# Pooling means as shifted adds, with an unsplit fp32 projection and filler matmuls, at the start of an encoder

**Profiler page.** The page is one execution under the profiler, slowest core; times in us unless marked ns, Lnnn a source line. Parts: engine busy times, 40 slices in busy tenths (PEclk is TensorE's granted clock), DMA queues, the critical chain, the costliest instruction groups (busy, mean ns, idle before and its releaser), DMA issues.

```text
span 1407.8 us, 21754 instructions
## 1 busy us (share of the span) xinstructions
PE 1379.2 (98%) x7543; PEld 1186.9 (84%) x7543; DVE 1132.1 (80%) x1224; ACT 930.2 (66%) x1067; POOL 21.4 (2%) x48
## 2 busy tenths in 40 slices
PE   8999999999999999999999999999999999999997
PEld 6999999999978878887887888788878878887885
DVE  3766664487589889888988988898899889879987
ACT  5645444343477767776776777677687777767775
POOL 2100000000000000000000000000000000000000
PEclk7999999999999999999999999999999999999999
DMA  8555555645479998999899899999989998998990
GB/s 272 193 185 179 181 182 187 210 151 180 152 264 338 373 363 320 360 367 367 319 362 372 318 367 362 363 323 356 370 322 363 359 371 316 361 374 318 361 352 30
DMA packets 205175, 417.44 MB, mean 297 GB/s; under 512 B 7556, under 2 KB 53700, under 8 KB 205140
## 3 DMA queue, kind: packets, MB, share of 16 engines
q1 hardware_dynamic: 204996, 416.44, 82.7%
q10 hardware_dynamic: 144, 0.52, 0.1%
HBM read 415.89 MB, written 1.05 MB: 296 GB/s over the span
## 4 chain that ended last, share of the span: by engine, by line
PE 95%; DVE 2%; ACT 1%; issue 1%; DMA 0%; ACTq 0%; SPq 0%; DVEq 0%
PE ps L1181 22%; PE ps L1180 22%; PE ps L1179 22%; PE ps L969 8%; PE ps L970 8%; PE ps L971 8%; PE ps L1213 2%; PE ps L1159 1%; DVE w_lo L677 1%; PE ps L1003 1%; PE ps L1170 1%; PE ps L1171 1%; ACT w_hi L485 1%; DMA tok<-x 0%; PE ps L1005 0%
## 5 line engine op out<-in xcount | busy, mean ns | idle before, releaser
L677 DVE TENSOR_TENSOR w_lo<-raw,w_hi 128x1024 fp32r<-128x1024 f32 x792 | 917.3, 1217 | 59.2 <-ACT w_hi L485 58.0
L485 ACT ACTIVATE w_hi<-raw 128x1024 fp32r<-128x1024 f32 x792 | 794.3, 1057 | 118.2 <-PE ps L1181 80.0
L1179 PE MATMUL ps<-w_hi,xg_hi 128*128 128x512 f32 x896 | 356.0, 397 | 7.6 <-DVE w_lo L677 6.0
L1181 PE MATMUL ps<-w_hi,xg_lo 128*128 128x512 f32 x896 | 354.9, 396 | 0.0
L1180 PE MATMUL ps<-w_lo,xg_hi 128*128 128x512 f32 x896 | 353.0, 394 | 0.0
L1179 PEld LDWEIGHTS ps<-w_hi,xg_hi 128*128 128x128 f32 x896 | 168.7, 188 | 48.0 <-DVE w_lo L677 9.1
L1180 PEld LDWEIGHTS ps<-w_lo,xg_hi 128*128 128x128 f32 x896 | 168.9, 188 | 38.8
L1181 PEld LDWEIGHTS ps<-w_hi,xg_lo 128*128 128x128 f32 x896 | 168.4, 188 | 37.4
L969 PE MATMUL ps<-n_hi,w_hi 128*128 128x258 f32 x656 | 187.8, 286 | 2.6 <-DVE n_lo L684 2.6
L970 PE MATMUL ps<-n_lo,w_hi 128*128 128x258 f32 x656 | 186.2, 284 | 0.0
L971 PE MATMUL ps<-n_hi,w_lo 128*128 128x258 f32 x656 | 185.9, 283 | 0.0
(11 more groups left out here) (170 smaller groups left out, 979.0 us busy)
## 6 DMA issues: line engine op xcount, KB each, us to landing
raw<-moe_w_gate SPq DMA_DIRECT2D x112, 1024.0 KB, 6.3
raw<-moe_w_up SPq DMA_DIRECT2D x112, 1024.0 KB, 7.3
raw<-moe_w_down SPq DMA_DIRECT2D x112, 1024.0 KB, 7.2
raw<-dense_w_gate SPq DMA_DIRECT2D x14, 1024.0 KB, 5.0
raw<-dense_w_up SPq DMA_DIRECT2D x14, 1024.0 KB, 5.0
raw<-dense_w_down SPq DMA_DIRECT2D x14, 1024.0 KB, 5.0
raw<-conv_w_in SPq DMA_DIRECT2D x12, 1024.0 KB, 5.2
raw<-conv_w_out SPq DMA_DIRECT2D x4, 1024.0 KB, 5.0
```

Source lines behind the costliest of these rows:

```text
L485: nc.scalar.activation(w_hi[:, q % RING, :], raw_sub(q), ACT.Copy).then_inc(hi_done, 1)
L677: nc.vector.tensor_tensor(w_lo[:, q % RING, :], raw_sub(q), w_hi[:, q % RING, :].bitcast(F32), ALU.subtract).then_inc(lo_done, 1)
L1179: mm(o, tok_hi, wh, start=first, stop=False)
L1181: return mm(o, tok_lo, wh, start=False, stop=last_one)
```

**Old kernel.**

- median of 3 runs: 1411.58 us (1410.11 to 1412.3)
- the profiled execution: 1409.55 us, span 1407.8 us
- mean granted TensorE clock: 0.99
- busy: TensorE, VectorE, ScalarE, GpSimd: 98%, 80%, 66%, 2%
- chain that ended last: PE 95%, DVE 2%, ACT 1%, issue 1%
- weight subtract on VectorE, 128x1024 (L677): 1217 ns, 792 times
- weight copy on ScalarE, 128x1024 (L485): 1057 ns, 792 times
- VectorE low half of a chunk, 128x258 (L684), in the chain: 0.48 to 0.67 us

**Computes.**

```python
def rms_norm(x, g):
    y = x * lax.rsqrt(jnp.mean(x * x, axis=-1, keepdims=True) + EPS)
    return y * g

def pool_mixer(h, w_grp, scale):          # 4 groups of 256 channels, windows 2, 4, 8, 16
    cs = jnp.cumsum(h, axis=1)
    pos = jnp.arange(1, T + 1)[:, None]
    for g, w in enumerate(POOL_WINDOWS):
        sl = slice(g * POOL_GROUP, (g + 1) * POOL_GROUP)
        c = cs[..., sl]
        lower = jnp.pad(c, ((0, 0), (w, 0), (0, 0)))[:, :T]
        mean = (c - lower) / jnp.minimum(pos, float(w))
        outs.append(jnp.einsum('btc,cd->btd', mean - h[..., sl], w_grp[g]))
    return jnp.concatenate(outs, axis=-1) * scale

h = concatenate([meta, x])
h = h + pool_mixer(rms_norm(h, pool_norm), pool_w, pool_scale)
h = h + swiglu(rms_norm(h, dense_norm), dense_w_gate, dense_w_up, dense_w_down)
# then the convolution mixer, the expert SwiGLU, and a final rms_norm without the meta tokens
```

**Modification.** The token scales are spread over the partitions as a row: VectorE makes diagonal matrices of them, TensorE multiplies these with ones, and ScalarE copies the row (r_row). The window means are then made from X by shifted adds, VectorE for groups 0 to 2 and GpSimd for group 3. ScalarE applies the gain, and the projection takes the raw weights and pooled_n in fp32, one product in place of three. The first two weight splits (hi(0), lo(0), hi(1), lo(1)) fall away. The 16-row token tile comes first. TensorE runs 8 matmuls of no use before the transposes and 12 behind the row. The reload of ring slot 0 waits for the projection.

```diff
-        tok_n = place("tok_n", A_AL + 512, [P, 3, D], F32)
-
-
-        band = place("band", A_AH, [P, len(WINDOWS) + 1, T], F32)
+
+        tn = place("tn", A_AH, [P, KD, T + 1], F32)
+        sum2 = place("sum2", A_AH + 9216, [P, KD, T], F32)
+        sum8 = place("sum8", A_AH + 18432, [P, 4, T], F32)
+        pooled = place("pooled", A_AL + 4096, [P, KD, NS], F32)
+        sum4 = place("sum4", A_AL + 12544, [P, 6, T], F32)
+        sum16 = place("sum16", A_AL + 19456, [P, 2, NS], F32)
+        r_row = place("r_row", A_AL + 21760, [P, 1, T], F32)
+        diag = place("diag", A_AL + 22848, [P, 3, P], F32)
+        pooled_n = place("pooled_n", A_NH, [P, KD, NS], F32)
...
+            sp.dma_start(tok[0:T - 2 * P, 2, :], x[0, 2 * P - N_META:SEQ, :]).then_inc(tok_in[2], 16)
             sp.dma_start(tok[0:N_META, 0, :], meta_tokens).then_inc(tok_in[0], 16)
             sp.dma_start(tok[N_META:P, 0, :], x[0, 0:P - N_META, :]).then_inc(tok_in[0], 16)
             sp.dma_start(tok[:, 1, :], x[0, P - N_META:2 * P - N_META, :]).then_inc(tok_in[1], 16)
-            sp.dma_start(tok[0:T - 2 * P, 2, :], x[0, 2 * P - N_META:SEQ, :]).then_inc(tok_in[2], 16)
...
                 if g >= RING:
                     sp.wait_ge(lo_done, 2 * (g - RING) + 2)
+                if g == RING:
+                    sp.wait_ge(sub_done, 2)
                 fill(g % RING, src, dst_pat, **sizes)
...
                     if g == RING - 2:
                         sp.wait_ge(tok_turned, 6)
-                        sp.wait_ge(tok_n_act, 1)
-                        sp.wait_ge(tok_n_dve, 2)
+                        sp.wait_ge(tok_squared, 3)
...
-            made = [0]
-
-            def banded(ins):
-                made[0] += 1
-                ins.then_inc(bands, 1)
-
-            wide = len(WINDOWS)
-            windows = WINDOWS + WINDOWS[-1:]
-            for i, w in enumerate(windows):
-                banded(pool.memset(band[:, i, :], 1.0 / w))
-
+            pool.memset(tn[:, :, 0:1], 0.0).then_inc(tn_zero, 1)
+
+            wide = slice(KD - 2, KD)
+            pool.wait_ge(row_copied, 1)
+            pool.wait_ge(x_act, 2)
+            pool.wait_ge(x_dve, 3)
+            pool.tensor_tensor(tn[:, wide, 1:T + 1], X[:, wide, :], r_row[:, :, :].to_broadcast([P, 2, T]), ALU.mult).then_inc(tn_done, 1)
+            pool.wait_ge(tn_done, 1)
+            pool.wait_ge(tn_zero, 1)
+            pool.tensor_tensor(sum2[:, wide, :], tn[:, wide, 1:T + 1], tn[:, wide, 0:T], ALU.add).then_inc(wide_sum, 1)
+            pool.wait_ge(wide_sum, 1)
+            pool.tensor_tensor(sum4[:, 4:6, 2:T], sum2[:, wide, 2:T], sum2[:, wide, 0:T - 2], ALU.add).then_inc(wide_sum, 1)
+            pool.wait_ge(wide_sum, 2)
+            pool.tensor_tensor(sum8[:, 2:4, 6:T], sum4[:, 4:6, 6:T], sum4[:, 4:6, 2:T - 4], ALU.add).then_inc(wide_sum, 1)
+            pool.wait_ge(wide_sum, 3)
             assert WINDOWS[-1] == OLD + 2 and WINDOWS[-2] <= OLD
-            pool.wait_ge(bands, made[0])
-            banded(pool.memset(band[:, wide, OLD:OLD + 1], 1.0 / (OLD + 1)))
-            pool.wait_ge(bands, made[0])
-
-            banded(pool.affine_select(out=band[:, :, :], in_=band[:, :, :], compare_op=ALU.is_ge, fill=0.0, base=0,
-                                      pattern=[[0, wide + 1], [1, T]], channel_multiplier=-1))
-            pool.wait_ge(bands, made[0])
-            for i, w in enumerate(windows):
-
-                banded(pool.affine_select(out=band[:, i, :], in_=band[:, i, :], compare_op=ALU.is_ge, fill=0.0, base=w - 1,
-                                          pattern=[[-1, T]], channel_multiplier=1))
-            pool.wait_ge(bands, made[0])
-            for i, w in enumerate(windows):
-                banded(pool.affine_select(out=band[:, i, :], in_=band[:, i, :], compare_op=ALU.not_equal, fill=1.0 / w - 1.0,
-                                          base=0, pattern=[[1, T]], channel_multiplier=-1))
-            pool.wait_ge(bands, made[0])
-
-            banded(pool.affine_select(out=band[:, wide, OLD:OLD + 1], in_=band[:, wide, OLD:OLD + 1], compare_op=ALU.not_equal,
-                                      fill=1.0 / (OLD + 1) - 1.0, base=OLD, pattern=[[0, 1]], channel_multiplier=-1))
-            assert made[0] == N_BANDS
+            pool.tensor_tensor(sum16[:, :, :], sum8[:, 2:4, OLD:T], sum8[:, 2:4, OLD - 8:T - 8], ALU.add).then_inc(wide_sum, 1)
+            pool.wait_ge(wide_sum, 4)
+            pool.tensor_scalar(sum16[:, :, 0:1], sum16[:, :, 0:1], (OLD + 2) / (OLD + 1), None, ALU.mult).then_inc(wide_sum, 1)
...
+            act.sem_inc(hi_done, 2)
...
-            for a, rows in enumerate((P, P, T - 2 * P)):
+            for n, (a, rows) in enumerate(((2, T - 2 * P), (0, P), (1, P))):
                 act.wait_ge(tok_in[a], 32 if a == 0 else 16)
                 nc.scalar.activation(xn[0:rows, 0:D], tok[0:rows, a, :], ACT.Square,
                                      accum_out=tss[0:rows, a:a + 1]).then_inc(tok_squared, 1)
-                act.wait_ge(tok_squared, a + 1)
+                act.wait_ge(tok_squared, n + 1)
             nc.scalar.activation(tss, tss, ACT.Sqrt, bias=eps, scale=1.0 / D).then_inc(tok_root, 1)
 
-            act.wait_ge(tok_turned, 1)
-            nc.scalar.activation(X[:, 0:4, 0:P], ps[:, 0, :].rearrange("p (k t) -> p k t", k=4), ACT.Copy).then_inc(x_act, 1)
-            act.wait_ge(tok_inverse, 1)
-            nc.scalar.activation(tok_n[:, 0, :], tok[:, 0, :], ACT.Copy, scale=tss[:, 0:1]).then_inc(tok_n_act, 1)
-            act.wait_ge(tok_turned, 3)
+            act.wait_ge(tok_turned, 4)
             nc.scalar.activation(X[:, 0:4, P:2 * P], ps[:, 2, :].rearrange("p (k t) -> p k t", k=4), ACT.Copy).then_inc(x_act, 1)
-            act.wait_ge(tok_turned, 5)
             nc.scalar.activation(X[:, :, 2 * P:T], ps[:, 4, 0:KD * (T - 2 * P)].rearrange("p (k t) -> p k t", k=KD),
                                  ACT.Copy).then_inc(x_act, 1)
-            hi(0)
-            hi(1)
-            act.wait_ge(x_dve, 3)
-            for c in range(KD):
-                act.wait_ge(d_ready, c + 1)
-                nc.scalar.activation(n_hi[:, c, :], ps[:, c, 0:NS], ACT.Copy,
-                                     scale=prm[:, PN + c:PN + c + 1]).then_inc(n_hi_done, 1)
+            act.wait_ge(row_ready, 1)
+            nc.scalar.activation(r_row[:, 0, :], ps[:, 5, 0:T], ACT.Copy).then_inc(row_copied, 1)
             hi(2)
+
+            def normed(g):
+                act.wait_ge(pooled_done, g + 1)
+                for c in (2 * g, 2 * g + 1):
+                    nc.scalar.activation(pooled_n[:, c, :], pooled[:, c, :], ACT.Copy,
+                                         scale=prm[:, PN + c:PN + c + 1]).then_inc(pooled_n_done, 1)
+            act.wait_ge(x_dve, 4)
+            normed(0)
             hi(3)
+            normed(1)
+            hi(4)
+            normed(2)
+            normed(3)
             residual_hi(1, range(4))
-            hi(4)
             residual_hi(1, range(4, KD))
             hi(5)
...
+            dve.sem_inc(lo_done, 2)
...
             dve.wait_ge(tok_turned, 2)
+            nc.vector.tensor_copy(X[:, 0:4, 0:P], ps[:, 0, :].rearrange("p (k t) -> p k t", k=4)).then_inc(x_dve, 1)
+            dve.wait_ge(tok_turned, 3)
             nc.vector.tensor_copy(X[:, 4:8, 0:P], ps[:, 1, :].rearrange("p (k t) -> p k t", k=4)).then_inc(x_dve, 1)
             dve.wait_ge(tok_root, 1)
             nc.vector.reciprocal(tss, tss).then_inc(tok_inverse, 1)
             dve.wait_ge(tok_inverse, 1)
-            nc.vector.tensor_scalar(tok_n[:, 1, :], tok[:, 1, :], tss[:, 1:2], None, ALU.mult).then_inc(tok_n_dve, 1)
-            R = T - 2 * P
-            nc.vector.tensor_scalar(tok_n[0:R, 2, :], tok[0:R, 2, :], tss[0:R, 2:3], None, ALU.mult).then_inc(tok_n_dve, 1)
-            dve.wait_ge(tok_turned, 4)
+            for a in range(3):
+                nc.vector.tensor_scalar(diag[:, a, :], ident[:, :], tss[:, a:a + 1], None, ALU.mult).then_inc(diag_done, 1)
+            dve.wait_ge(tok_turned, 5)
             nc.vector.tensor_copy(X[:, 4:8, P:2 * P], ps[:, 3, :].rearrange("p (k t) -> p k t", k=4)).then_inc(x_dve, 1)
             dve.wait_ge(tok_turned, 6)
             nc.vector.tensor_copy(prm[:, :], ps[:, 6, 0:64]).then_inc(x_dve, 1)
-            dve.wait_ge(x_dve, 3)
-            lo(0)
-            lo(1)
-
-            for c in range(KD):
-                dve.wait_ge(n_hi_done, c + 1)
-                nc.vector.scalar_tensor_tensor(out=n_lo[:, c, :], in0=ps[:, c, 0:NS], scalar=prm[:, PN + c:PN + c + 1],
-                                               in1=n_hi[:, c, :].bitcast(F32), op0=ALU.mult,
-                                               op1=ALU.subtract).then_inc(n_lo_done, 1)
+            dve.wait_ge(row_copied, 1)
+            dve.wait_ge(x_act, 2)
+            dve.wait_ge(x_dve, 4)
+            dve.wait_ge(tn_zero, 1)
+
+            def scaled_tokens(a, b):
```

(99 more changed lines are left out.)

**Predicted.** Behind the first 42 us, unbroken TensorE work sets the end. Residual updates near 23 us plus at most 10.7 put the dense layer at about 34, 8 us earlier: 1403.5 us forecast, range 1400 to 1408.5.

**Outcome.** The kernel needs nearly the same time, 0.35% less.

The changed kernel took 1407.76 us (median of 8 runs, 1403.44 to 1408.18) against 1411.63 us before (8 runs, 1410.11 to 1412.48): a ratio of 0.9965, 95% interval 0.9954 to 0.9976, so 3.9 us faster where 8.1 were forecast. The profiled execution took 1407.94 us with a span of 1406.0; that of before, at 1409.55 us, lies 2 us under its own median, so the two traces differ by 1.8 us of span and not by 3.9.

A forecast was written before the change was run, and what follows sets the result against it.

The forecast's parts named there:

- That the gain is made in the first 42 us, on the path to the dense layer: Kernel start: the change acts only in the first 42 us; the dense layer goes on at about 34 us, 8 us earlier.
- The VectorE path to the residual updates: From about 12 us, VectorE's operations take 9.4 us plus about 1.5 beside GpSimd, so residual updates begin near 23 us.
- The single costs: VectorE operations before the residual updates: about 1,080 elements 1.3 us each, about 540 elements 0.7 each, weight subtract 1.2.
- the allowance for GpSimd: VectorE's path before the residual updates: about 1.5 us added for GpSimd working beside it.
- GpSimd's own work: Group 3's work before the residual updates: five operations of 544 elements take about 7.7 us, ending near 20 us, in time.
- The projection of groups 0 and 1 done in time for the updates: TensorE before the residual updates: four fp32 products per group, 1.16 us each at half clock; group 1 ends near 22.6 us.
- That what is gained at the start passes through whole: Behind the first 42 us: TensorE is busy without a break and sets the end, so the start's gain passes whole.
- The strongest way to a slower kernel: Dense layer starts at half clock for 16 us, giving back 8 us; with VectorE 3 us slower, 1414 us; slower chance 0.05.

**Why the forecast had the right side and twice the gain.**

**Main cause of the gain.** The kernel before spent 16.5 us (10.96 to 27.44) on banded matmuls, with TensorE granted 0.50 of its clock, its 1.2 GHz level, from 12 to 29 us, and began the residual updates (VectorE's additions of the projection's result to X) at 31.41 us. The end of the banded stretch in its chain:

```profile
27.44 0.51 PE ps L969
```

The changed kernel reaches the updates at 26.59 us through VectorE, and its dense layer resumes at 37.66 us in place of 42.07: 4.4 us. That there was so much to gain lay in the clock. With the banded matmuls kept and 14 filler matmuls (products of no use, 8 before the transposes and 6 behind them) the kernel took 1403.85 us against 1410.55 without them and 1406.36 for the changed one, all on the same chip; in its profile the clock stayed at 1.00 to 50 us, the updates began at 24.23 and the dense layer resumed at 34.91 us. With the first 8 fillers alone, in an execution whose clock stayed up, the banded stretch took 9.6 us. So the changed kernel avoided a stretch that was slow because of the half clock, by a path that is longer than that stretch at full clock.

**That the gain is made in the first 42 us, on the path to the dense layer: right.** Behind it the two kernels run alike: from the first expert matmul to the end it is 1,013.4 us in the changed kernel and 1,013.1 in the one before.

**The VectorE path to the residual updates, 9.4 us of its own and 1.5 for GpSimd beside it: this step missed.** It took 14.5 us (12.07 to 26.59) and not 10.9. The single costs were right: without GpSimd's work, scaling and adding 1,088 elements took 1.30 us each and operations on 516 to 544 elements 0.62 to 0.74. But the path has nine of the latter and not eight, the ninth being the window mean of group 3, which took 0.62 us. The rest, 3.0 us, is the allowance for GpSimd, which was mis-sized. Five operations ran 4.5 us longer beside GpSimd (the first addition 2.33 us and not 1.30). With GpSimd's adds left out, the distance from the first VectorE operation to the resumed dense layer fell from 25.6 to 21.1 us. With the same adds given to VectorE it was 25.0 us, and the kernel took 1404.31 us, 0.9955 of the kernel before (the changed one 0.9965, with overlapping intervals): GpSimd's help was worth nothing. The forecast took its 1.5 us from operations on 258 elements, 0.66 and 0.49 us, each of which overlapped a GpSimd operation only in part. GpSimd's own work ended at 22.0 us and not near 20, still before VectorE wanted it at 26.0.

In the changed kernel's trace the two engines take turns, as far as GpSimd's times, which are rough in a profile, can tell:

```profile
12.12 2.44 POOL L437 TENSOR_TENSOR tn<-X,r_row 128x544 f32<-128x544 f32 x1 [9.81 <-ACT r_row L516]
14.64 2.02 POOL L440 TENSOR_TENSOR sum<-tn 128x544 f32<-128x544 f32 x1
```

GpSimd's scaling, from 12.12 us, ended at 14.56, and VectorE's addition of 1,088 elements, from 13.39, ended 1.15 us after that, about the 1.30 it needs alone; GpSimd's next, from 14.64 and 2.02 us long, ended 0.95 us after VectorE's had. The Trainium skill, "SBUF — State Buffer", section "SBUF: two separate sides", calls the port pair that VectorE and GpSimd share an exclusive lock held for the whole instruction, taken also by a VectorE operation with two SBUF inputs, against a GpSimd operation that reads SBUF. These ends and the two kernels without GpSimd's work agree with it.

**The projection of groups 0 and 1 done in time for the updates, near 22.6 us: in time, but later.** TensorE worked at half clock there until 24.1 us, and ended these two groups at 24.9 us, 1.7 before the first update:

```profile
18.36 6.56 PE L1040 MATMUL ps<-pooled_n,raw 128*128 128x258 f32 x16 [3.99 <-ACT pooled_n L522]
```

VectorE waited for no product; it was late itself. A small cost was not in the sum: ScalarE scaled group 3 from 26.71 to 27.62 us before it could square the first new chunk, so from the first update to the resumed dense layer it took 11.1 us, where the kernel before took 10.7.

**That what is gained at the start passes through whole, TensorE being busy without a break behind it: wrong in this trace.** The dense layer resumed 4.4 us earlier, but at half clock to 41.2 us, which cost 1.5: the norm statistics ahead of the routing to the experts began at 360.92 us against 363.84, 2.9 earlier. In the routing TensorE does pause: it stood idle from 386 to 387 us, and in the kernel before from 389 to 390. The clock fell at 386 us, before the gather, the matmuls that pick the experts' tokens (in the kernel before it fell at 391, inside it), and the first expert matmul came at 392.63 against 394.67, 2.0 earlier. The span ended 1.8 us earlier. The start of the statistics and the gather in the two chains:

```profile
360.92 0.79 PE ps L1114 x8
...
387.37 3.66 PE ps L1184 x16
```
```profile
363.84 0.78 PE ps L1089 x8
...
390.13 2.94 PE ps L1159 x16
```

First the changed kernel, then the one before: the same sixteen instructions of the gather took 0.72 us more.

**The strongest way to a slower kernel, a dense layer that starts at half clock and stays there for 16 us: a small part of it came.** The clock did fall as the dense layer resumed, but for 3.5 us, which cost 1.5 us and not 8. In the profile of the same kernel run again it did not fall there at all.

**Open.** Of the 8.1 us that were forecast, 3.7 were missing when the dense layer resumed and 2.6 more were lost behind it, so the two traces account for a gain of 1.8. The other 2.1 of the measured 3.9 us are how far the profiled execution of the kernel before lay under its own median, and no trace shows such a median run. No trace shows a run of the changed kernel at 1403.4 to 1404.0 us (two of the first eight, mean clock 0.995 against 0.992 in most others). The difference, about 4 us, is of the size of a low stretch avoided, but which one was not seen, and the mean clock is a weak sign (below). Nor was it tried what fp32 projection and dropped weight splits bring by themselves.

**What to carry to other kernels.**

Before an algorithm is replaced because its matmuls are slow, look at the clock they were granted: here 14 useless matmuls, run before the real ones were ready (1403.85 us in four runs), did more than moving the work to two other engines (1406.36 us in seven). Work given to GpSimd beside VectorE was not free here: while both worked on SBUF tensors, it cost the path as much as the same work in VectorE's own queue, and that is how to price it. And a gain of a few microseconds ahead of long stages must be followed through every later pause of TensorE, where the clock may fall at another place.

**What the runs showed of the hardware.**

- The clock in the records is 1.00 from the start of every trace, yet the first matmuls ran at half rate. In the changed kernel's profile the 16 filler instructions from 2.31 us took 3.78 us (0.24 each) and 24 later ones of the same shape, from 11.45 us, took 2.92 (0.12 each). So the array began at its 1.2 GHz level, and neither that level nor the rise from it is in the record. The Trainium skill, "TensorE: Matmul & The Clock Gate", Part 1, says that an idle TensorE is at half rate by default and warns not to trust single clock events of a trace; both agree with these numbers. The later ones in the timeline:

```profile
11.45 2.92 PE L1005 MATMUL ps<-before,ones 128*128 128x128 f32 x24
```

- A high mean of the granted clock does not mark a fast execution. Of 22 runs of the kernel before on one chip, the six with 0.995 to 0.997 took 1410.13 to 1413.18 us, and the three fastest, 1406.33 to 1406.67 us, had 0.993 and 0.994.
- When the clock rises varies from execution to execution. The 16 token transposes took 3.6 us in the kernel before and in one profile of the changed kernel, and 2.0 in the profile of the same kernel run again. On one chip, the kernels without GpSimd's adds and with them on VectorE, alike up to there, took 3.7 and 2.0 us for them. That moved everything behind them. The two groups of the changed kernel, each from 0 to 13 us, first profile first:

```profile
L1017 PE MATMUL ps<-ident,tok 128*128 128x128 f32 x16 | 3.6, 422 | 0.0
```
```profile
L1017 PE MATMUL ps<-ident,tok 128*128 128x128 f32 x16 | 2.0, 276 | 0.0
```

- So the first VectorE operation of one and the same kernel began at 12.07 us in one execution and at 10.61 in another. Runs of the kernel before spread from 1405.12 to 1414.64 us over the chips used.
